# Gated attention branches: where the gate, the division by the row sum and the importance columns are computed

### What does this kernel compute?

```python
# T = 2048 tokens, D = 1024; NSA: 8 heads in 2 groups; FoX: 8 heads; head width 64
u = rms_norm(h, norm_mix)
gates = sigmoid(gate_n)                       # 3 branches x 8 heads, per token
s_c = q @ kcmp * scale - slope * dist_c       # 127 compressed blocks
p_cmp = masked_softmax(s_c, dist_c >= 0)      # rows with no valid entry are zeros
o_cmp = p_cmp @ vcmp
imp = einsum(p_cmp, overlap)                  # summed over the 4 heads of a group
sel_idx = top_k(where(forced, 1e9, where(valid, imp, -1)), 16)
o_sel = attention over the 16 selected blocks of 64 keys
o_win = attention over a sliding window of 512 keys
o_n = gates[0] * o_cmp + gates[1] * o_sel + gates[2] * o_win
o_f = forgetting_attention(q_f, k_f, v_f, f_logit)
mg = sigmoid(u @ w_merge_gate + b); g_a, g_b = split(mg)
h = h + (g_a * (o_n @ w_branch_nsa) + g_b * (o_f @ w_branch_fox)) @ w_out
h = h + square(relu(rms_norm(h) @ w_up)) @ w_down
out = rms_norm(h)
```

### Which lines change?

Before, the end of a `cmp`, `win` or `sel` unit on VectorE is three dependent operations: the row sum times (1 + exp(-gate)), the reciprocal of that, and the product of 64 output columns with it. `cmp` goes straight to the output tile `otm`, the others to one of two buffers that GpSimd adds to `otm`. The importance columns are a step of their own (`imp`) with another reciprocal and product, and GpSimd adds them up over heads. VectorE adds the 1 to the exponentials of the gates.

After, every unit end is a reciprocal of the row sum and one product, which for `cmp` units of the later token groups takes all 97 columns. All three branches go to one of three buffers; GpSimd multiplies by the gate and writes (`cmp`) or adds (`win`, `sel`) to `otm`, and copies or adds the importance columns before. The `imp` step is gone, and with it the tile by which the output bank was held longer in the plan. ScalarE makes the gates with exp(-ln(1 + exp(-x))) ahead of the first tile. Buffers of the front stage now share memory with the new ones.

```diff
-        wb, cb = o_bank(at_, len(wl) + 1), o_bank(at_ + 1, 3)
+        wb, cb = o_bank(at_, len(wl) + 1), o_bank(at_ + 1, 2)
-        if tg >= 2:
-            wt[2]['post'].append(('imp', ct[0]['u']))
...
-            act.activation(out=ga, in_=ga, func=AF.Exp, scale=-1.0).then_inc(gate_exp, 1)
+            act.activation(out=ga, in_=ga, func=AF.Exp, scale=-1.0)
             step.inc(act.activation(out=spx..., in_=gates[:, :, 24:32], func=AF.Exp, scale=-1.0))
             step.wait_ge()
             act.activation(out=spx, in_=spx, func=AF.Ln, bias=1.0).then_inc(decay_set, 1)
+            step.inc(act.activation(out=ga, in_=ga, func=AF.Ln, bias=1.0))
+            step.wait_ge()
+            act.activation(out=ga, in_=ga, func=AF.Exp, scale=-1.0).then_inc(gate_set, 1)
...
-            w.wait_ge(gate_exp, 1)
-            dve.tensor_scalar(out=ga, in0=ga, scalar1=1.0, scalar2=None, op0=ALU.add).then_inc(gate_set, 1)
...
+            def unit_end(u):
+                ob, tg = u['bank'], u['tg']
+                r, den = rec[n_post % 2], Obv[ob][:, :, 64]
+                w.wait_ge(valued, u['end'])
+                if u['kind'] == 'cmp' and tg == 0:
+                    step.inc(dve.tensor_scalar(out=r, in0=den, scalar1=1e-30, scalar2=None, op0=ALU.max))
+                    step.wait_ge()
+                    step.inc(dve.reciprocal(out=r, in_=r))
+                else:
+                    step.inc(dve.reciprocal(out=r, in_=den))
+                if u['kind'] == 'fox':
+                    nv, c = 64, 512 + (2 * u['p'] + u['a']) * 64
+                    to = otm[:, 4 * tg:4 * tg + 4, c:c + 64]
+                else:
+                    nv = 97 if u['kind'] == 'cmp' and tg >= 2 else 64
+                    to = tmpos[add_no[u['u']] % NTMP][:, :, 0:nv]
+                    w.wait_ge(added, add_no[u['u']] - NTMP)
+                step.wait_ge()
+                dve.tensor_tensor(out=to, in0=Obv[ob][:, :, 0:nv], in1=r.unsqueeze(2).to_broadcast([128, 4, nv]), op=ALU.mult).then_inc(unit_out, 1)
...
+                    g, tg, tmp = u['g'], u['tg'], tmpos[add_no[a[0]] % NTMP]
+                    c = g * 4 + u['hl']
+                    gate = gates[:, 4 * tg:4 * tg + 4, {'cmp': 0, 'sel': 8, 'win': 16}[u['kind']] + c].unsqueeze(2).to_broadcast([128, 4, 64])
+                    w.wait_ge(gate_set, 1)
                     w.wait_ge(unit_out, unit_no[a[0]])
-                    pool.tensor_tensor(out=dst, in0=dst, in1=tmpos[add_no[a[0]] % 2], op=ALU.add).then_inc(added, 1)
+                    if u['kind'] == 'cmp':
+                        if tg >= 2:
+                            imp = impacc[:, 4 * tg - 8:4 * tg - 4, g, :]
+                            if u['hl'] == 0:
+                                step.inc(pool.tensor_copy(out=imp, in_=tmp[:, :, 65:97]))
+                            else:
+                                step.inc(pool.tensor_tensor(out=imp, in0=imp, in1=tmp[:, :, 65:97], op=ALU.add))
+                        pool.tensor_tensor(out=dst, in0=tmp[:, :, 0:64], in1=gate, op=ALU.mult).then_inc(added, 1)
+                    else:
+                        step.inc(pool.tensor_tensor(out=tmp[:, :, 0:64], in0=tmp[:, :, 0:64], in1=gate, op=ALU.mult))
+                        step.wait_ge()
+                        pool.tensor_tensor(out=dst, in0=dst, in1=tmp[:, :, 0:64], op=ALU.add).then_inc(added, 1)
```

More of the change, by code:

```diff
@@ L545, in build_program @@
     lead_banks = [gr['bank'] for gr in agroups if gr['kind'][0] == 'mg']
-    unit_no, imp_no, add_no, cut_no, imp_add_no = {}, {}, {}, {}, {}
+    unit_no, add_no, cut_no = {}, {}, {}
     for kind, *a in steps:
@@ L552, in build_program @@
             unit_no[a[0]] = len(unit_no) + 1
-            if u['kind'] in ('win', 'sel'):
+            if u['kind'] != 'fox':
                 add_no[a[0]] = len(add_no) + 1
[L555 to L558, removed]
         elif kind == 'exp' and tiles[a[0]]['cuts']:
@@ L595, in build_program @@
         last_turned, merge_mm, tail_mm = sem('last_turned'), sem('merge_mm'), sem('tail_mm')
-        xn_set, front_by_act, gelu_exp, gate_exp, decay_set, exped = (sem(n) for n in ('xn_set', 'front_by_act', 'gelu_exp', 'gate_exp', 'decay_set', 'exped'))
+        xn_set, front_by_act, gelu_exp, gate_set, decay_set, exped = (sem(n) for n in ('xn_set', 'front_by_act', 'gelu_exp', 'gate_set', 'decay_set', 'exped'))
         sig_set, squared, rstd_set, relu_set, act_step = (sem(n) for n in ('sig_set', 'squared', 'rstd_set', 'relu_set', 'act_step'))
-        sums_zero, small_set, u_set, front_by_dve, gelu_sum, gelu_set, vc_one, gate_set = (sem(n) for n in (
-            'sums_zero', 'small_set', 'u_set', 'front_by_dve', 'gelu_sum', 'gelu_set', 'vc_one', 'gate_set'))
-        cut_set, unit_out, imp_out, sel_set, taken, split_set, last_ot = (sem(n) for n in ('cut_set', 'unit_out', 'imp_out', 'sel_set', 'taken', 'split_set', 'last_ot'))
+        sums_zero, small_set, u_set, front_by_dve, gelu_sum, gelu_set, vc_one = (sem(n) for n in (
+            'sums_zero', 'small_set', 'u_set', 'front_by_dve', 'gelu_sum', 'gelu_set', 'vc_one'))
+        cut_set, unit_out, sel_set, taken, split_set, last_ot = (sem(n) for n in ('cut_set', 'unit_out', 'sel_set', 'taken', 'split_set', 'last_ot'))
         merged, resid, sq_sum, vn_set, up_set, ost_set, dve_step = (sem(n) for n in ('merged', 'resid', 'sq_sum', 'vn_set', 'up_set', 'ost_set', 'dve_step'))
-        ident_set, ones_set, added, imp_added, prepped, fv1_one, pool_step = (sem(n) for n in (
-            'ident_set', 'ones_set', 'added', 'imp_added', 'prepped', 'fv1_one', 'pool_step'))
+        ident_set, ones_set, added, prepped, fv1_one, pool_step = (sem(n) for n in (
+            'ident_set', 'ones_set', 'added', 'prepped', 'fv1_one', 'pool_step'))
         uT_t = sbt('uT', [128, 8 * T], BF16)
@@ L692, in build_program @@
         rec = [cv.alloc([4], F32) for _ in range(2)]
[L693 to L698, removed]
+        NTMP = 3
+        tmpos = [cv.alloc([4, 97], F32) for _ in range(NTMP)]
         cbias2 = cv.alloc([2], F32)
-        ss = cv.alloc([16, 16], F32)
-        rstd = cv.alloc([16], F32)
-        staging = [RG[:, (cv.off - 64 - 1024) // 2:(cv.off - 64) // 2], identf[:, 0:256].bitcast(BF16)]
+        staging = [cv.alloc([512], BF16), identf[:, 0:256].bitcast(BF16)]
         topkV = topkVC[:, 0:256].rearrange('p (a b) -> p a b', a=8)
@@ L716, in build_program @@
         ghb = Carver(pt_off + 4096).alloc([512], BF16)
+        cv1 = Carver(cv.off - 64 - 1600)
+        ss = cv1.alloc([16, 16], F32)
+        w2b = cv1.alloc([128], BF16)
+        posb = cv1.alloc([64], BF16)
+        cbias = cv1.alloc([2], F32)
+        rstd = cv1.alloc([16], F32)
         spx, cneg, tsum, cref, r1 = (Carver(fv1_off + 512 * j).alloc([128], F32) for j in range(5))
@@ L925, in unit_free @@
                         w.wait_ge(front_by_dve, gr['dve'])
-                elif u['before'] in imp_no:
-                    w.wait_ge(imp_out, imp_no[u['before']])
                 else:
@@ L1295, in unit_end @@
                 ob, tg = u['bank'], u['tg']
+                r, den = rec[n_post % 2], Obv[ob][:, :, 64]
                 w.wait_ge(valued, u['end'])
-                if u['kind'] == 'fox':
[L1298 to L1308, removed]
-                else:
-                    step.inc(dve.tensor_tensor(out=fs, in0=den, in1=ginv, op=ALU.mult))
+                if u['kind'] == 'cmp' and tg == 0:
[4 more added lines that the diff above has]
+                    step.inc(dve.reciprocal(out=r, in_=den))
@@ L1311, in unit_end @@
+                if u['kind'] == 'fox':
+                    nv, c = 64, 512 + (2 * u['p'] + u['a']) * 64
+                    to = otm[:, 4 * tg:4 * tg + 4, c:c + 64]
+                else:
+                    nv = 97 if u['kind'] == 'cmp' and tg >= 2 else 64
+                    to = tmpos[add_no[u['u']] % NTMP][:, :, 0:nv]
+                    w.wait_ge(added, add_no[u['u']] - NTMP)
                 step.wait_ge()
-                step.inc(dve.reciprocal(out=fs, in_=fs))
-                step.wait_ge()
@@ L1391, in vector_program @@
                     unit_end(units[a[0]])
-                elif kind == 'imp':
-                    n_post += 1
-                    importance(units[a[0]])
                 elif kind == 'topk':
@@ L1513, in gpsimd_program @@
                     u = units[a[0]]
-                    c = u['g'] * 4 + u['hl']
-                    dst = otm[:, 4 * u['tg']:4 * u['tg'] + 4, c * 64:(c + 1) * 64]
-                    w.wait_ge(unit_out, unit_no[a[0]])
-                    pool.tensor_tensor(out=dst, in0=dst, in1=tmpos[add_no[a[0]] % 2], op=ALU.add).then_inc(added, 1)
[L1518 to L1522, removed]
+                    g, tg, tmp = u['g'], u['tg'], tmpos[add_no[a[0]] % NTMP]
+                    c = g * 4 + u['hl']
+                    gate = gates[:, 4 * tg:4 * tg + 4, {'cmp': 0, 'sel': 8, 'win': 16}[u['kind']] + c].unsqueeze(2).to_broadcast([128, 4, 64])
```

(7 more changed lines are left out.)

### Where does the old version spend its time?

One profiled execution on the slowest core, in us unless ns is written; L12 is line 12 of the kernel. 1 busy time (PEld: TensorE's weight loads), 2 busy tenths in 40 slices (PEclk: granted clock), 3 DMA queues, 4 the chain that ended last, 5 costly groups with the idle time before them and its releaser, 6 DMA issues.

```text
span 1165.5 us, 25381 instructions; the slowest of 8 cores (1158.8 to 1165.5 us)
## 1 busy us (share of the span) xinstructions
PE 1116.5 (96%) x8607; PEld 603.8 (52%) x8607; DVE 620.2 (53%) x1394; ACT 606.9 (52%) x1248; POOL 72.9 (6%) x136
## 2 busy tenths in 40 slices
PE   2898999999999998999999999999999999999997
PEld 1555666675766666644444444444444444444443
DVE  1565667455534334544343477455656474747477
ACT  4755998998999998932222355311121202030354
POOL 1000232122110000000000000000000000000000
PEclk9999999999999999999999999999999999999999
DMA  9963111121131045082032235812211222212034
GB/s 195 234 137 50 26 28 29 27 41 27 27 56 24 16 81 91 2 289 37 10 64 37 55 70 79 160 37 37 37 37 37 37 37 37 37 37 37 1 127 163
DMA packets 42523, 75.28 MB, mean 65 GB/s; under 512 B 22592, under 2 KB 28480, under 8 KB 38432
## 3 DMA queue, kind: packets, MB, share of 16 engines
q0 software_dynamic: 5184, 34.15, 17.1%
q1 hardware_dynamic: 37216, 39.52, 12.2%
HBM read 89.38 MB, written 8.39 MB: 84 GB/s over the span
## 4 chain that ended last, share of the span: by engine, by line
PE 91%; DMA 3%; issue 2%; DVE 2%; ACT 1%; DVEq 0%; POOL 0%; ACTq 0%; SPq 0%; POOLq 0%
PE bank L822 60%; PE bank L975 13%; PE bank L1019 9%; PE bank L995 7%; DMA RG<-x 2%; PE bank L978 1%; PE bank L1056 1%; DMA prm_s<-prm 0%; ACT RG L1180 0%; ACT RG L1138 0%; PE bank L869 0%; PE bank L832 0%; DVE RG L1439 0%; ACT RG L1147 0%; DVE RG L1320 0%
## 5 line engine op out<-in xcount | busy, mean ns | idle before, releaser
L1180 ACT ACTIVATE RG<-bank 128x512 bf16<-128x512 f32 (+1 forms) x752 | 366.3, 605 | 27.0 <-PE bank L975 15.4
L822 PE MATMUL bank<-uT,arena 128*128 128x512 bf16 x1712 | 377.4, 379 | 0.5 <-DVE uT L1248 0.5
L822 PE MATMUL bank<-arena,RG 128*128 128x512 bf16 x1280 | 277.6, 379 | 0.0
L822 PEld LDWEIGHTS bank<-uT,arena 128*128 128x128 bf16 x1712 | 167.2, 98 | 200.6 <-issue 0.8
L975 PE MATMUL bank<-RG 100*128 100x512 bf16 (+6 forms) x816 | 246.7, 338 | 6.7 <-issue 3.4
L1215 ACT ACTIVATE RG<-bank 128x512 f32<-128x512 f32 x128 | 76.3, 597 | 305.5 <-PE bank L822 302.3
L995 PEld LDWEIGHTS bank<-RG 128*128 128x128 bf16 x2864 | 170.3, 97 | 83.6 <-issue 7.2
L995 PE MATMUL bank<-RG 128*128 128x65 bf16 (+1 forms) x2864 | 209.1, 194 | 3.9 <-DVE RG L1388 1.5
L822 PEld LDWEIGHTS bank<-arena,RG 128*128 128x128 bf16 x1280 | 125.2, 98 | 151.0
L1421 DVE TENSOR_TENSOR RG<-RG,bank 128x512 f32<-128x512 f32 x256 | 174.6, 686 | 47.4 <-PE bank L822 46.8
L1459 DVE TENSOR_TENSOR RG<-RG 128x512 bf16<-128x512 f32 x128 | 88.4, 692 | 131.5 <-ACT RG L1215 131.5
(11 more groups left out here) (115 smaller groups left out, 629.8 us busy)
## 6 DMA issues: line engine op xcount, KB each, us to landing
arena<-wall POOLq DMA_DIRECT2D x30, 1024.0 KB, 10.0
RG<-x SPq DMA_DIRECT2D x32, 512.0 KB, 13.9
out<-RG SPq DMA_DIRECT2D x32, 256.0 KB, 2.1
RG<-RG SPq DMA_DIRECT2D x32, 64.0 KB, 2.0
RG<-identf SPq DMA_DIRECT2D x32, 64.0 KB, 2.0
RG<-c_qx SPq DMA_DIRECT2D x8, 144.0 KB
arena<-wall POOLq DMA_DIRECT2D x4, 256.0 KB, 18.6
RG<-wall POOLq DMA_DIRECT2D x1, 1024.0 KB, 11.6
```

Of the source, the lines that this page charges most:

```text
L822: i = pe.matmul(out=banks[bank][:, 0:cols], lhsT=lhsT(k), rhs=rhs(k), start=k == 0, stop=k == n - 1)
L1180: act.activation(out=PT[t % NPT][:, 0:d['cols']], in_=banks[t % 4][:, 0:d['cols']], func=AF.Exp).then_inc(exped, 1)
```

### What were the times without the change?

| what | before |
|---|---|
| median time (lowest to highest) | 1168.57 us (1167.9 to 1186.96) |
| profiled execution: its own time; its span | 1167.03 us; 1165.5 us |
| PE busy | 1116.5 us (96%) |
| DVE busy | 620.2 us (53%) |
| ACT busy | 606.9 us (52%) |
| POOL busy | 72.9 us (6%), 136 instructions |
| mean granted TensorE clock of the cores | 0.994 to 0.997 |

### What was predicted before the run?

TensorE was taken to bound the attention; 1 to 2 us back from banks, 1 us or so lost at the top-k and nothing for ScalarE were summed as -2 to +1 us, giving 1167.5 us, range 1161 to 1174.

### What happened to the run time?

Change in run time: -0.23%.

| | before | after |
|---|---|---|
| median time | 1168.38 us | 1165.75 us |
| ratio to before, 95% interval | | 0.9977 [0.9969, 0.9984] |
| span of the slowest core; mean of the eight, profiled execution | 1165.5; 1162.2 us | 1164.2; 1161.6 us |

What follows compares the result with a forecast made beforehand.

Steps and rivals of the forecast that it cites:

- the class, within 2%: Whole kernel: a time within 2% of the kernel before, given a chance of 0.95.
- earlier bank releases: In the attention, output banks come free earlier with less VectorE work, giving back 1 to 2 us.
- lost at the top-k: Ahead of each top-k GpSimd ends about 0.8 us later, VectorE waits for it; 1 us or so given back.
- ScalarE's two new operations: They fall into the 3.6 us in which ScalarE waits for the first scores and cost nothing.
- the sign: Whole kernel: a sum of -2 to +1 us, with 1167.5 us predicted.
- about 20 us of work off VectorE: Unit ends: gate products about 15 us, importance products with reciprocals about 7.5 us removed, some 2 us added for wider products.
- the rival: Attention: GpSimd products near 1.0 us, VectorE blocked on buffers, some 24 pairs losing 0.8 us each, 1188 us; no own chance.

### Why was the prediction right, and what it left out?

The time, 1165.75 us, lies in the range given (1161 to 1174 us) and the class, within 2%, was right. The forecast added 1 to 2 us won by earlier bank releases, about 1 us lost at the top-k, and nothing for ScalarE's two new operations; these terms make -1 to 0 us, and it gave -2 to +1 us and a time 1 us under before. -2.6 us were measured, and what decided them was in no term, so the sign came out right by luck.

**Main cause of the measured outcome.** The kernel before lost about 4 us at about 461 us on the cores that set its time: TensorE stood (0.8 to 3.2 us by core, 3.2 on the slowest) with nothing that it waited for, and on the three slowest cores then ran a few microseconds at 1.2 GHz. The changed kernel has no gap there. That is shown by holding one 1 MB weight load back, with nothing else changed: the kernel before falls from its 1167.56 us in the same comparison to 1163.87 us (0.9962 [0.9949, 0.9975]), below the 0.9977 of the change, while the changed kernel stays at 0.9981 [0.9971, 0.999] with it. With the load out of the way of both, the change is not faster; the two ratios put it at about 0.2%, 2 us, slower. Their intervals just overlap, but all runs that the ratios take of the changed kernel with the load held (1164.7 to 1166.7 us) lie above all of the kernel before with it (1162.8 to 1164.3 us). The operations of the change with the list of steps of before kept the gap (2.8 us on the slowest core) and gained nothing (1.0005); with the load held as well they took 0.9973.

What the gap is: the transfers show it. Instruction packets have queues of their own in the profile (q8 and q14; columns: packets, MB, share of the 16 DMA engines). The kernel before, slowest core, in the 7 us from the issue of the load, without an instruction packet:

```profile
DMA packets 85, 0.70 MB, mean 99 GB/s; under 512 B 0, under 2 KB 0, under 8 KB 0
...
q0 software_dynamic: 85, 0.70, 63.8%
```

and in the 3.2 us that follow, up to the matmul that ends the gap:

```profile
q0 software_dynamic: 58, 0.35, 53.5%
q8 instruction: 1, 0.02, 1.8%
```

After, slowest core, in the 7 us from the issue of the same load:

```profile
q0 software_dynamic: 100, 0.82, 65.6%
q8 instruction: 1, 0.02, 0.8%
```

On all eight cores of before the next 16 KB instruction packet starts 4.9 to 7.7 us after the load's issue, on the slowest core 7.7, and TensorE goes on 2.5 to 2.7 us behind it (464.14 against 461.64 us on the slowest core); on the cores of after it starts 1.4 to 3.0 us after the issue, amid the same load, and there is no gap. It is the 44th packet of this queue in every kernel, so it can be followed: in before it starts 10.6 to 13.5 us behind the 43rd, with the load held 7.2 to 8.3 us. The load thus delays this fetch by 3.6 us in the mean of the cores, in after (8.1 against 7.3 us) by only 0.8. That the packet holds TensorE's instructions is inferred from its place and from the even distance at which TensorE goes on. The Trainium skill, in "Runtime: NRT & Kernel Launch", section "Instruction fetch mechanics", says that a sequencer fetches its program in 16 KiB blocks over a DMA queue of its own, and that the cost of crossing a block is mostly hidden; the packets here agree in size (16 KB), and this place is one where it wasn't hidden. Why the load delays the fetch so little in after is not shown: its TensorE program differs by a few waits only, and the list of steps of before with the changed operations moved the gap by just two matmuls. As far as the runs show, what the changed kernel gained is an accident of layout.

**What removing VectorE's work is worth (forecast 1 to 2 us).** Right in kind, a little low: counted from the first of the attention's 752 exponentials, the cores are 1.8 us ahead at the 301st and 2.6 us at the 321st. With the list of steps of before the changed operations gave 2.0 and 2.8 us there, so it is the operations that win it. TensorE's waits on cuts, importance products, unit ends and ScalarE fell from 3.4 to 0.6 us on the slowest cores. The forecast took about 20 us of work off VectorE, nearly all of it idle time otherwise; VectorE's busy time fell by 11 us. About 4.6 us of the difference are operations that got slower beside GpSimd's products (the cuts 51.1 to 55.0 us, the last products of the top-k 1.2 to 1.9 us), which the forecast left out; the rest isn't split.

**What the later preparation of the top-k costs (forecast 0.8 us later, 1 us given back).** The mechanism was right and the size too small. GpSimd prepares the scores of the top-k, VectorE waits for them, and TensorE waits for the cast behind. VectorE's longest wait grew from 2.5 to 3.8 us and TensorE's from 1.0 to 2.2 us, and on five of eight cores it is followed by a stretch at 1.2 GHz, such as this one in after (from the columns of the stretches: the last three are granted clock, DMA share, GB/s):

```profile
276.00:282.00 6.00, 3.81 (x41) 2.13 (x40) 1.90 (x10) 3.54 (x8) 3.20 (x5) 1.00 0.01 2
282.00:288.00 6.00, 6.00 (x51) 3.19 (x50) 2.29 (x13) 4.57 (x10) 0.00 (x0) 0.72 0.10 24
```

Before had no fall of the clock at this place. The three cores without the fall lost 1.2 us here, the five with it 2.8. With GpSimd's two preparing operations moved ahead of the gate products, the wait fell to 0.4 us and the time to 1162.07 us (0.995 [0.9937, 0.9963]), about 3 us below the change. So of the 2.6 us won by the 321st exponential, 2.2 were given back by the 341st. The prediction priced the wait at about its size (1 us, 1.2 measured) and forgot the clock behind it (1.6 us more on five cores).

**GpSimd as the new limit (the rival: products near 1.0 us, VectorE blocked on the buffers, 1188 us).** It didn't come: the products took 621 and 627 ns, the adds 659 against 678, and from 104 to 290 us no wait of VectorE for a buffer shows on the slowest core of after.

**ScalarE's two operations (forecast: free).** They are: ScalarE's longest wait for first scores is 2.5 us where it was 3.6, and the first exponential starts no later (105.9 against 106.0 us, mean of the cores).

**What stays open.** The part behind the last exponential is 0.5 to 0.7 us longer in every kernel with the operations of after, though no instruction of it was changed. The traces tell where: the matmuls behind the attention take the same time to 0.01 us and start 0.3 us sooner, but from the end of the last matmul to the end it is 8.1 us instead of 7.2. The last store to the output lands 2.5 to 3.1 us behind VectorE's last operation instead of 1.8 to 1.9, and on every core of these kernels, on none with the operations of before, an 8 KB instruction packet runs 1.5 to 2.1 us behind that operation, amid the store. After, slowest core, the last 3.5 us, and the last store (KB, us from issue to landing):

```profile
q14 instruction: 1, 0.01, 0.6%
...
out<-RG SPq DMA_DIRECT2D x1, 256.0 KB, 3.0
```

and before, where no instruction packet is listed in the last 2.5 us:

```profile
out<-RG SPq DMA_DIRECT2D x1, 256.0 KB, 2.1
```

That the packet delays the store is inferred; no run moves it. Nor is it explained why, with the load held in both, the changed kernel loses another 0.9 us against before between the 641st and the last exponential.

### What carries over to other kernels?

A time set by the slowest of eight cores can hang on a gap that no engine causes: look for waits ended by "issue" on the slowest cores before pricing a change of a few microseconds, and test the transfer that runs beside them. When work moves to an engine that also feeds a serial step (here GpSimd and the top-k), put that step's operations first in its order; here that was worth about 3 us, more than the move itself. And a change that wins by half a per cent or less needs an experiment that keeps the old order of the work, as its operations and its layout can each carry the difference.

### What did the runs show of the hardware?

GpSimd's operations slow VectorE where both operands are in SBUF. The top-k's last product, which reads two SBUF tiles (ns min/median/max), before:

```profile
L1339 DVE TENSOR_TENSOR RG<-RG x4: 286/292/293, 185.8 to 293.8; 128x128 bf16<-128x128 f32 x4
```

and after:

```profile
L1309 DVE TENSOR_TENSOR RG<-RG x4: 279/462/679, 186.2 to 295.3; 128x128 bf16<-128x128 f32 x4
```

From 106 to 290 us the cuts of 128 columns, with two SBUF operands too, went from 288 to 351 ns, while the products that read an output bank stayed at 425 ns. It is the overlap that counts: in after (slowest core) the 95 cuts of 128 columns with no GpSimd operation beside them took at most 227 ns, the 33 with one 400 ns in the mean; of the four top-k products two met one (632 and 679 ns) and two did not (279 and 293 ns). That agrees with the Trainium skill, "SBUF — State Buffer", section "Who interferes with whom": a VectorE instruction with two SBUF inputs contends with a GpSimd instruction that reads SBUF, one with at most one, outside VectorE's two-port modes, does not.

An instruction fetch can come late behind a large transfer: the same 16 KB packet started 3.6 us later in the mean of the cores with a 1 MB load beside it than without. And a wait of TensorE can cost more than its length: behind 2.2 us (after) and 3.2 us (before) the granted clock was at 1.2 GHz for part of the next microseconds, a mean of 0.72 over a stretch of 6 us in both. It need not: three cores of after had the same 2.2 us wait and kept 2.4 GHz.
